# Loads at the start of a fused two-block kernel: first tile of x, constants, pooling matrices and one scale block in another order

## The chip, the cores and the metric

One core of one Trainium2 chip runs the whole program. The metric is device microseconds of one execution; lower is better. The engines are TensorE (PE, its weight loads PEld), VectorE (DVE), ScalarE (ACT), GpSimd (POOL) and SyncE (SP); SP, ACT and POOL issue DMAs.

## The reference

Two blocks follow each other on x of 256 tokens by 2048 channels, all in float32. The change lies in the first one, at its start:

```python
shift, scale, gate = ada_modulation(c, w_mod, b_mod)   # silu(c) @ w_mod + b_mod, split in three
h = rms_norm(x) * (1.0 + scale) + shift
u, g = jnp.split(h @ w_in, 2, axis=-1)
pooled = centred_window_mean(u_i, w) - u_i             # per group i, w in (2, 4, 8, 16)
y = einsum(pooled, w_grp) * pool_scale
x = x + gate * ((y * silu(g)) @ w_out)                 # then rms_norm(x) * final_norm_g
```

The second block is a gated delta net followed by a banded attention. Its masks, identity and triangular matrices are part of the constants that the change splits.

## The kernel before

**Layout.** Channels lie on the 128 partitions, so x is 16 tiles (`kt`) of 128 by 256. Every engine runs a list of instructions written out by hand; semaphores join them. An engine, and SP's list of DMA issues too, runs in order: an issue that waits holds up all issues behind it.

**Modulation.** A scale or shift of one tile needs a 1 MB block of `w_mod`. SP loads the blocks into `mod_ring` (four slots); DVE multiplies a block by silu(c) and sums it (L1658, `mod_column`), which raises `s_mod_used` and frees the slot. `scale_at` and `shift_at` are tables that give a block's place in the stream.

**First projection (u).** ACT scales tile kt of x by its scale (L1233, `modulated`, raises `s_hu`); PE multiplies it with two 512 KB weight pieces, half 0 and half 1, in `u_ring` (L797; eight slots, so tile kt reuses the slots of kt-4). `u_piece(kt, half)` on SP waits for `s_u_used[half]`, raised by PE when it has read the old piece. For tiles 0 to 3 PE leaves out one of the eight products of half 1 until the root of the mean square is known, because its sums share a bank (`row_sums`, then ACT's `rsqrt`, then `s_root`). So the first piece with half 1 that reuses a slot, `u_piece(4, 1)`, waits until after that root.

**Squares.** ACT squares x four tiles at a time (L1241), DVE adds and folds them (L1712), and PE sums them with the matrix of ones, a part of `consts`.

**What comes next.** ACT takes u out of PSUM (L1253, `u_by_token`), PE applies the pooling matrices `window` (L831, L833), ACT and DVE split the result in a high and a low part (L1263 `pooled_hi`, L1774 `pooled_lo`), and PE starts on the weight stream `raw`, which ACT (L1200) and DVE (L1688) split into `w_hi` and `w_lo`, eight slabs ahead. The stream of all later stages is the same loop. POOL loads `consts` after silu(c), `window` after the sum of squares (`s_stat`), then 32 gate blocks of 512 KB, x again (L580) and `w_ab`.

Of the kernel before, what the change touches and what calls it, by code (L numbers as in the profile page):

```python
# [21 lines left out]
P = 128  # L22
# [18 lines left out]
MASKED = -3e38  # L41
# [41 lines left out]
V_BMOD, V_PSC, V_FG, V_NW0, V_NW1, V_CONV = 0, 48, 64, 80, 96, 112  # L83
V_ONW, V_QNW, V_KNW, V_ALOG, V_DTB, V_END = 304, 305, 306, 307, 323, 339

C_ID, C_MASK, C_ONE, C_UP, C_BD, C_M1, C_M2, C_END = 0, 128, 256, 384, 640, 768, 896, 1024


class Num:
# [89 lines left out]
def scale_at(kt):  # L179

    return kt if kt < 5 else kt + 1 + max(kt - 6, 0) // 2
# [28 lines left out]
def program(nc, weights, mod_w, x_t, c_d, vecs_d, consts_d, window_d, w_ab_d, bias_d, out_d):  # L210
    ctx = ExitStack()
    with ctx:
# [10 lines left out]
        def sem(name):  # L223
            return ctx.enter_context(nc.semaphore(name))
# [16 lines left out]
        xres = at("xres", [P, KT, T], F32)  # L241
# [7 lines left out]
        vecs = at("vecs", [P, V_END], F32)  # L249
        consts = at("consts", [P, C_END], F32)  # L250
# [125 lines left out]
        s_mod = [sem(f"s_mod{i}") for i in range(MOD_SLOTS + 2)]  # L376
        s_mod_used = sem("s_mod_used")
        s_c = sem("s_c")
        s_gate_in = [sem(f"s_gate_in{i}") for i in range(6)]
        s_x_again = [sem(f"s_x_again{i}") for i in range(4)]  # L380
        s_u = [sem(f"s_u{i}") for i in range(U_SLOTS)]
# [106 lines left out]
        @block.sync  # L488
        def _(sp):
            sp.dma_start(c_all[:], c_d.to_broadcast([P, D])).then_inc(s_c, 16)  # L490
            sp.dma_start(vecs[:], vecs_d).then_inc(s_vec, 16)

            def mod_block(i):

                if 4 <= i < 26 or i >= 28:
                    sp.wait_ge(s_mod_used, mod_before(i) + 1)
                elif i >= 26:
                    sp.wait_ge(s_pool, 2 if i == 26 else 4)
                slot = MOD_SLOT[i]
                to = mod_ring[:, slot] if slot < MOD_SLOTS else mod_late[:, slot - MOD_SLOTS]  # L500
                sp.dma_start(to, mod_w[i]).then_inc(s_mod[slot], 16)

            def u_piece(kt, half):

                slot = 2 * (kt % 4) + half
                if kt >= 4:
                    sp.wait_ge(s_u_used[half], kt - 3)
                row = (2 * kt + half) * P
                sp.dma_start(u_ring[:, slot], weights[row:row + P, :]).then_inc(s_u[slot], 16)

            def land(q, slot):
                sp.dma_start(raw[:, slot], weights[bass.ds((q + U_PIECES).times(P).v, P), :]
                             ).then_inc(s_raw[slot], 16)

            def piece(q):

                if q >= RAW_SLOTS:
                    sp.wait_ge(s_lo, q - RAW_SLOTS + 1)
                land(Num(q), q % RAW_SLOTS)

            for kt in range(KT):
                if kt not in (5, 6):
                    mod_block(scale_at(kt))
                if kt < 4:
                    sp.dma_start(xres[:, 4 * kt:4 * kt + 4], x_t[:, 4 * kt:4 * kt + 4]).then_inc(s_x[kt], 16)
                if kt != 5:
                    u_piece(kt, 0)
                if kt == 4:
                    mod_block(shift_at(0))
                    mod_block(scale_at(5))  # L530
                    mod_block(scale_at(6))
                    u_piece(5, 0)
                u_piece(kt, 1)
                if kt in (7, 9, 11, 13):
                    mod_block(shift_at((kt - 5) // 2))
            for kt in range(5, 8):
                mod_block(shift_at(kt))
            for kt in (8, 9):
                mod_block(shift_at(kt))
            for q in range(8):  # L540
                piece(q)
            for kt in (10, 11):
                mod_block(shift_at(kt))
            for kt in range(12, KT):
                for q in (2 * kt - 16, 2 * kt - 15):
                    piece(q)
                mod_block(shift_at(kt))
            for q in range(16, 56):
                piece(q)

            def slabs_between(a, b):
                with sp.Fori(a // 4, b // 4) as i:
                    for k in range(4):
                        sp.wait_ge(s_lo, Num(k - 3, i, 4).v)
                        land(Num(k, i, 4), k)


            slabs_between(56, N_SLABS)
            for k in range(6):
                sp.wait_ge(s_y, k + 1)  # L560
                of = slice(k, k + 1) if k < 3 else slice(3, 4)
                at_ = slice(0, 2 * GC) if k < 3 else (slice(0, GC), slice(GC, GC + HALF), slice(GC + HALF, 2 * GC))[k - 3]
                y = vo[:, 4 * of.start:4 * of.stop].rearrange("p k t -> p (k t)")
                sp.dma_start(out_d[:, of.start, at_], y[:, at_]).then_inc(s_outs[k], 16)
            for k in range(6):
                sp.wait_ge(s_outs[k], 16)
# [3 lines left out]
        def _(pool):  # L570
# [1 line left out]
            pool.memset(small[:, 1:2], -0.5 * float(np.log(P))).then_inc(s_eps, 1)  # L572
            pool.memset(small[:, 2:3], P * EPS * EPS).then_inc(s_eps, 1)
            pool.wait_ge(s_silu_c, 1)
            pool.dma_start(consts[:], consts_d).then_inc(s_con, 16)
            pool.wait_ge(s_stat, 1)
            pool.dma_start(window[:], window_d).then_inc(s_window, 16)
            def x_again(j):

                pool.dma_start(xres[:, 4 * j:4 * j + 4], x_t[:, 4 * j:4 * j + 4]).then_inc(s_x_again[j], 16)  # L580
# [18 lines left out]
            for j in (2, 3):  # L599
                pool.wait_ge(s_gate, 29 + j)  # L600
                x_again(j)
            pool.wait_ge(s_opnd, O_Z)
            pool.dma_start(ab_raw[:], w_ab_d.rearrange("p k c -> p (k c)")).then_inc(s_ab, 16)

# [91 lines left out]
        def _(pe):  # L696
# [283 lines left out]
            def decay_and_beta_by_token():  # L980

                pe.wait_ge(s_ab_dve, 1)
                for half in range(2):
                    at_ = 1536 + half * 2 * HEADS
                    last = nc.tensor.transpose(misc[:, at_:at_ + 2 * HEADS],
                                               ab_c[0:2 * HEADS, half * P:(half + 1) * P],
                                               ident[0:2 * HEADS, 0:2 * HEADS])
                last.then_inc(s_ab_mm, 1)
# [197 lines left out]
        def _(act):  # L1186
# [41 lines left out]
            def modulated(kt):  # L1228

                act.wait_ge(s_mod_used, scale_at(kt) + 1)  # L1230
                if kt % 4 == 0:
                    act.wait_ge(s_x[kt // 4], 16)
                nc.scalar.activation(vo[:, kt], xres[:, kt], ACT.Copy, scale=modv[:, KT + kt:KT + kt + 1]  # L1233
                                     ).then_inc(own.up(s_hu), 1)
# [30 lines left out]
            def gate_g(j):  # L1265
# [2 lines left out]
                src = acc[:, j] if j < 2 else misc[:, (j - 2) * 2 * GC:(j - 1) * 2 * GC]  # L1268
                nc.scalar.activation(wide(vo, 4 * j), src, ACT.Silu).then_inc(own.up(s_silu_g), 1)

            act.wait_ge(s_c, 16)
            nc.scalar.activation(silu_b[:], c_all[:], ACT.Silu).then_inc(own.up(s_silu_c), 1)
            act.wait_ge(s_eps, 3)
            for kt in range(4):
                modulated(kt)
                squares(kt)
            modulated(4)
            act.wait_ge(s_stat, 1)
            rsqrt(roots[:], misc[:, 2 * GC:2 * GC + T + 2], s_root, scale=1.0 / D)
# [195 lines left out]
            def first_blocks(j):  # L1475

                for k in range(2):
                    act.wait_ge(s_lx[k], 16 * (j + 1))
                off_diagonal(C_M1)

            def solve_copies(j, step):
# [171 lines left out]
        def _(dve):  # L1653
# [355 lines left out]
            def log_decays(i):  # L2009

                dve.wait_ge(*own.last())
                dve.wait_ge(s_sums_b, 32 * (i + 1))
                add(rest[:], sums_b[:, 0, :, P - 1], less_sums[:, BATCH * i:BATCH * (i + 1)])
                for half in range(2):
                    for h in range(BATCH):
                        col = half * HEADS + BATCH * i + h
                        k = BATCH * T + h * P if half else h * T
                        nc.vector.scalar_tensor_tensor(out=dec_t[:, k:k + P], in0=consts[:, C_MASK:C_MASK + P],
                                                       scalar=less_sums[:, col:col + 1], in1=sums_b[:, half, h],
                                                       op0=ALU.add, op1=ALU.add).then_inc(own.up(s_dve), 1)  # L2020
                dve.wait_ge(*own.last())
                across = dec_t[:, 0:BATCH * T].rearrange("p (h t) -> p h t", h=BATCH)[:, :, P:T]
                add(across, sums_b[:, 1], rest[:].unsqueeze(2).to_broadcast([P, BATCH, P]), done=s_logs)
# [392 lines left out]
def build_consts():  # L2416
    r, c = np.arange(P)[:, None], np.arange(P)[None, :]
    one = np.ones((P, P))
    half, quarter = c // 64 == r // 64, c // 32 == r // 32
    return np.concatenate([r == c, (r > c) * MASKED, one, r <= c, one, quarter, half & ~quarter, ~half],  # L2420
                          axis=1).astype(np.float32)


# [25 lines left out]
```

## Time and profile before

| what | value |
|---|---|
| runs | 1360.09, 1361.77 (median), 1363.68 us |
| profiled execution | 1363.39 us, span 1361.6 us |
| granted TensorE clock, mean | 0.997 |
| PE busy | 1350.6 us (99%) |
| DVE busy | 989.6 us (73%) |
| ACT busy | 748.8 us (55%) |
| chain that ended last | PE 90%, DVE 5%, DMA 3% |
| HBM read | 301.41 MB |

Shares of busy time are means over stages with different limits, and a busy PE is not a PE at its peak, since the ends of matmuls are modelled. A stage is read by what ends the waits in it. In a timeline's row the bracket gives the engine's idle time ahead of the instruction and what ended it.

### The profile page before, as it was taken

The numbers are of one execution on the slowest core, as the hardware profiler recorded it, in microseconds if no ns is written. First come the engines' busy times: TensorE is split into PE (matmuls) and PEld (weight loads), VectorE is DVE, ScalarE is ACT, GpSimd is POOL, SyncE is SP. The second block draws the span as 40 slices with busy tenths as digits, with TensorE's granted clock in tenths as the row PEclk, the third lists the DMA queues.
The fourth block names the chain that finished last, engine by engine and source line by source line (L and its number), as shares of the span: only waits on it lengthen the run. The fifth ranks groups of instructions, "written<-read, shape, count | busy, mean of one in ns | idle before, by whom it ended". The sixth has DMA issues, their size and how long they took to land.

```text
span 1361.6 us, 20113 instructions
## 1 busy us (share of the span) xinstructions
PE 1350.6 (99%) x7631; PEld 1144.9 (84%) x7631; DVE 989.6 (73%) x1279; ACT 748.8 (55%) x984; POOL 91.0 (7%) x170
## 2 busy tenths in 40 slices
PE   8999999999999999999999999999999999999999
PEld 4445999988888888888999988888888888888887
DVE  3567999978679999899677668765576676666652
ACT  2214445455666566545788775467466566566431
POOL 0000022000001001010000000000023032000000
PEclk9999999999999999999999999999999999999999
DMA  9999999856576776574544756645767777755762
GB/s 381 414 417 359 362 362 409 312 194 199 172 255 197 238 241 228 179 271 142 192 155 155 220 192 218 206 160 187 216 212 227 205 237 217 209 194 171 231 192 87
DMA packets 107861, 320.48 MB, mean 235 GB/s; under 512 B 34992, under 2 KB 35392, under 8 KB 103296
## 3 DMA queue, kind: packets, MB, share of 16 engines
q1 hardware_dynamic: 67392, 261.30, 55.5%
q0 software_dynamic: 14976, 51.70, 11.1%
q10 hardware_dynamic: 25408, 6.29, 2.2%
q8 instruction: 60, 0.98, 0.3%
q14 instruction: 25, 0.20, 0.0%
HBM read 301.41 MB, written 19.94 MB: 236 GB/s over the span
## 4 chain that ended last, share of the span: by engine, by line
PE 90%; DVE 5%; DMA 3%; issue 1%; SPq 1%; ACT 0%; DVEq 0%; ACTq 0%
PE acc L772 36%; PE acc L774 18%; PE acc L714 4%; PE acc L715 4%; PE acc L716 4%; PE misc L797 3%; PE acc L797 3%; PE misc L1027 3%; DVE w_lo L1688 2%; PE acc L706 2%; PE acc L703 2%; PE acc L705 2%; DMA mod_ring<-mod_w 1%; DMA u_ring<-weights 1%; PE misc L706 1%; PE misc L705 1%
## 5 line engine op out<-in xcount | busy, mean ns | idle before, releaser
L772 PE MATMUL acc<-b_op,w_hi 128*128 128x512 f32 x1792 | 634.7, 398 | 2.1 <-DVE vo L1732 2.1
L1688 DVE TENSOR_TENSOR w_lo<-raw,w_hi 128x1024 fp32r<-128x1024 f32 x392 | 469.1, 1221 | 196.1 <-ACT w_hi L1200 192.5
L1200 ACT ACTIVATE w_hi<-raw 128x1024 fp32r<-128x1024 f32 x392 | 403.6, 1053 | 255.6 <-DMA raw<-weights 112.9
L774 PE MATMUL acc<-b_op,w_lo 128*128 128x256 f32 x1792 | 500.8, 279 | 0.0
L772 PEld LDWEIGHTS acc<-b_op,w_hi 128*128 128x128 f32 x1792 | 337.1, 188 | 80.7 <-DVE vo L1732 2.4
L774 PEld LDWEIGHTS acc<-b_op,w_lo 128*128 128x128 f32 x1792 | 338.5, 189 | 0.2
L772 PE MATMUL acc<-a_op,w_hi 128*128 128x512 f32 x512 | 179.2, 395 | 0.2 <-DVEq L1869 0.2
L774 PE MATMUL acc<-a_op,w_lo 128*128 128x256 f32 x512 | 142.7, 279 | 0.0
L772 PEld LDWEIGHTS acc<-a_op,w_hi 128*128 128x128 f32 x512 | 96.0, 187 | 22.5 <-DVEq L1869 0.5
L774 PEld LDWEIGHTS acc<-a_op,w_lo 128*128 128x128 f32 x512 | 96.5, 188 | 0.1
L1658 DVE CUSTOM_DVE_ANT_0 mod_ring<-mod_ring,silu_b,vecs 128x2048 f32<-128x2048 f32 x26 | 61.1, 2350 | 46.7 <-DMA mod_ring<-mod_w 46.7
L797 PE MATMUL acc<-u_ring,vo 128*128 128x512 f32 x128 | 59.6, 611 | 4.3 <-ACT vo L1233 2.2
L797 PE MATMUL misc<-u_ring,vo 128*128 128x512 f32 x128 | 57.5, 592 | 0.0
L797 PEld LDWEIGHTS acc<-u_ring,vo 128*128 128x128 f32 x128 | 24.4, 194 | 36.7 <-issue 31.4
L714 PE MATMUL acc<-w_hi,b_op 128*128 128x512 f32 x128 | 50.2, 392 | 0.0
L715 PE MATMUL acc<-w_lo,b_op 128*128 128x512 f32 x128 | 49.9, 390 | 0.0
L797 PEld LDWEIGHTS misc<-u_ring,vo 128*128 128x128 f32 x128 | 24.3, 190 | 30.4 <-issue 30.2
L716 PE MATMUL acc<-w_hi,b_op 128*128 128x512 f32 x128 | 49.8, 389 | 0.0
L714 PE MATMUL acc<-w_hi,a_op 128*128 128x512 f32 x124 | 48.3, 390 | 0.0
L715 PE MATMUL acc<-w_lo,a_op 128*128 128x512 f32 x124 | 48.3, 389 | 0.0
L716 PE MATMUL acc<-w_hi,a_op 128*128 128x512 f32 x124 | 48.2, 389 | 0.0
L1233 ACT ACTIVATE vo<-xres,modv 128x256 f32<-128x256 f32 x16 | 8.1, 508 | 64.2 <-DVE modv L1658 64.2
(285 smaller groups left out, 1896.0 us busy)
## 6 DMA issues: line engine op xcount, KB each, us to landing
raw<-weights SPq DMA_DIRECT2D x392, 512.0 KB, 4.5
mod_ring<-mod_w SPq DMA_DIRECT2D x26, 1024.0 KB, 12.5
u_ring<-weights SPq DMA_DIRECT2D x32, 512.0 KB, 10.8
gate_ring<-weights POOLq DMA_DIRECT2D x30, 512.0 KB, 8.6
mod_late<-mod_w SPq DMA_DIRECT2D x6, 1024.0 KB, 7.8
p_d<-p_tt ACTq DMA_DIRECT2D x4, 768.0 KB, 3.5
p_tt<-p_d ACTq DMA_DIRECT2D x16, 192.0 KB, 8.3
xres<-x_t SPq DMA_DIRECT2D x4, 512.0 KB, 15.9
```

The costliest lines, as they stand in the source:

```text
L705: nc.tensor.matmul(to, wh[:, ch], xl, start=False, stop=False, skip_group_check=True)
L706: last = nc.tensor.matmul(to, wl[:, ch], xh, start=False, stop=end and m % 2 == 1, skip_group_check=True)
L714: nc.tensor.matmul(to, xh[:, t], wh, start=kt == 0, stop=False)
L715: nc.tensor.matmul(to, xh[:, t], wl, start=False, stop=False)
L716: last = nc.tensor.matmul(to, xl[:, t], wh, start=False, stop=end)
L772: nc.tensor.matmul(to, w_hi[:, slot, ch], op[:, kt], start=kt == 0, stop=False, skip_group_check=True)
L774: last = nc.tensor.matmul(to[:, 0:T], w_lo[:, slot, ch], op[:, kt, 0:T], start=False, stop=kt == KT - 1, skip_group_check=True)
L797: last = nc.tensor.matmul(bank(2 * j + half), vo[:, kt, half * P:(half + 1) * P], u_ring[:, 2 * (kt % 4) + j // 2, j % 2 * GC:(j % 2 + 1) ...
L1027: last = nc.tensor.matmul(misc[:, k:k + P], tile_of(lhs, half, h), tile_of(rhs, half, h), start=True, stop=True)
L1200: nc.scalar.activation(w_hi[:, m.c % HL_SLOTS], raw[:, q.c % RAW_SLOTS], ACT.Copy).then_inc(own.up(s_hi), 1)
L1658: nc.vector.tensor_tensor_reduce(out=tile, in0=tile, in1=weight, scale=1.0, scalar=start, op0=ALU.mult, op1=ALU.add, accum_out=out).then_i ...
L1688: nc.vector.tensor_tensor(w_lo[:, slot], raw[:, q.c % RAW_SLOTS], w_hi[:, slot].bitcast(F32), ALU.subtract).then_inc(own.up(s_lo), 1)
```

## The change

Four loads move, and one of ACT's steps:

- SP loads the first tile of x alone (128 KB) and its three neighbours behind the second scale block. ACT waits for the first tile by a semaphore of its own.
- `vecs` (170 KB) is issued by ACT and not by SP.
- POOL loads only the ones of `consts` at the start (64 KB of 512), and the remaining 448 KB after its last reload of x, with a semaphore on which PE, ACT and DVE wait before their first use. `window` is loaded when eight tiles are modulated, not at the sum of squares.
- SP issues `scale_at(6)` behind `u_piece(5, 0)` and `u_piece(4, 1)`, and not ahead of them.
- ACT squares tiles 0 to 3 one step later each, so that `modulated` comes first.

```diff
             for kt in range(KT):
                 if kt not in (5, 6):
                     mod_block(scale_at(kt))
-                if kt < 4:
+                if kt == 0:
+                    sp.dma_start(xres[:, 0:1], x_t[:, 0:1]).then_inc(s_x_first, 16)
+                if kt == 1:
+                    sp.dma_start(xres[:, 1:4], x_t[:, 1:4]).then_inc(s_x[0], 16)
+                if 1 <= kt < 4:
                     sp.dma_start(xres[:, 4 * kt:4 * kt + 4], x_t[:, 4 * kt:4 * kt + 4]).then_inc(s_x[kt], 16)
                 if kt != 5:
                     u_piece(kt, 0)
                 if kt == 4:
                     mod_block(shift_at(0))
                     mod_block(scale_at(5))
-                    mod_block(scale_at(6))
                     u_piece(5, 0)
                 u_piece(kt, 1)
+                if kt == 4:
+                    mod_block(scale_at(6))
...
-            pool.dma_start(consts[:], consts_d).then_inc(s_con, 16)
-            pool.wait_ge(s_stat, 1)
+            pool.dma_start(consts[:, 0:P], consts_d[:, 0:P]).then_inc(s_con, 16)
+            pool.wait_ge(s_hu, 8)
             pool.dma_start(window[:], window_d).then_inc(s_window, 16)
...
                 x_again(j)
+            pool.dma_start(consts[:, P:C_END], consts_d[:, P:C_END]).then_inc(s_con_rest, 16)
...
+            act.dma_start(vecs[:], vecs_d).then_inc(s_vec, 16)
             act.wait_ge(s_c, 16)
...
-            for kt in range(4):
+            modulated(0)
+            for kt in range(1, 4):
                 modulated(kt)
-                squares(kt)
+                squares(kt - 1)
+            squares(3)
             modulated(4)
```

On SP, the issues of tiles 4 and 5 stood like this (the three blocks of `mod_w` in one row are the first shift and scales 5 and 6; the pieces behind them are (5, 0), (4, 1), (5, 1)):

```order
L501 DMA mod_ring<-mod_w 128x2048 [waits s_mod_used]
L509 DMA u_ring<-weights 128x1024 [waits s_u_used0]
L501 DMA mod_ring<-mod_w 128x2048 [waits s_mod_used] x3
L509 DMA u_ring<-weights 128x1024 [waits s_u_used0]
L509 DMA u_ring<-weights 128x1024 [waits s_u_used1] x2
```

and stand like this now:

```order
L502 DMA mod_ring<-mod_w 128x2048 [waits s_mod_used]
L510 DMA u_ring<-weights 128x1024 [waits s_u_used0]
L502 DMA mod_ring<-mod_w 128x2048 [waits s_mod_used] x2
L510 DMA u_ring<-weights 128x1024 [waits s_u_used0]
L510 DMA u_ring<-weights 128x1024 [waits s_u_used1]
L502 DMA mod_ring<-mod_w 128x2048 [waits s_mod_used]
L510 DMA u_ring<-weights 128x1024 [waits s_u_used1]
```

Scale block 6 moved from ahead of the first issue that waits for `s_u_used1` to behind it.

On ACT, the first tiles stood like this (`t_56` to `t_58` hold squares, `vo` the modulated tiles; `s_xq0` to `s_xq3` tell of x's four loads):

```order
L1233 ACTIVATE vo<-xres,modv 128x256 [waits s_xq0,s_mod_used,s_eps]
L1241 ACTIVATE t_56<-xres 128x1024 [waits s_xq0]
L1233 ACTIVATE vo<-xres,modv 128x256 [waits s_mod_used]
L1241 ACTIVATE t_57<-xres 128x1024 [waits s_xq1]
L1233 ACTIVATE vo<-xres,modv 128x256 [waits s_mod_used]
L1241 ACTIVATE t_58<-xres 128x1024 [waits s_xq2]
L1233 ACTIVATE vo<-xres,modv 128x256 [waits s_mod_used]
L1241 ACTIVATE t_57<-xres 128x1024 [waits s_dve,s_xq3]
L1233 ACTIVATE vo<-xres,modv 128x256 [waits s_xq1,s_mod_used]
```

and stand like this now:

```order
L1243 ACTIVATE vo<-xres,modv 128x256 [waits s_x_first,s_mod_used,s_eps]
L1243 ACTIVATE vo<-xres,modv 128x256 [waits s_xq0,s_mod_used]
L1251 ACTIVATE t_56<-xres 128x1024 [waits s_xq0]
L1243 ACTIVATE vo<-xres,modv 128x256 [waits s_mod_used]
L1251 ACTIVATE t_57<-xres 128x1024 [waits s_xq1]
L1243 ACTIVATE vo<-xres,modv 128x256 [waits s_mod_used]
L1251 ACTIVATE t_58<-xres 128x1024 [waits s_xq2]
L1251 ACTIVATE t_57<-xres 128x1024 [waits s_dve,s_xq3]
L1243 ACTIVATE vo<-xres,modv 128x256 [waits s_xq1,s_mod_used]
```

Each square moved behind the next tile's modulation, so that the last two squares stand together behind tile 3.

## Rows read from the trace of the kernel before

**Rows 1.** Busy time by stretch: engines' busy us (xcount), granted clock, DMA share, GB/s.

```profile
20.00:40.00 20.00, 19.89 (x49) 8.86 (x50) 12.08 (x12) 5.36 (x7) 0.00 (x0) 1.00 1.02 416
...
46.00:60.00 14.00, 11.99 (x25) 5.03 (x24) 5.23 (x6) 1.67 (x4) 0.00 (x0) 0.88 1.02 415
...
100.00:120.00 20.00, 20.00 (x48) 8.83 (x47) 14.74 (x17) 2.27 (x5) 0.49 (x1) 1.00 1.02 418
...
180.00:240.00 60.00, 60.00 (x502) 60.00 (x502) 56.22 (x74) 28.61 (x28) 13.23 (x25) 1.00 1.03 409
...
240.00:275.00 35.00, 34.82 (x230) 31.55 (x229) 33.47 (x46) 17.16 (x17) 2.65 (x5) 1.00 0.87 302
```

**Rows 2.** Timeline of SP's DMA issues: start, us, line, destination<-source, xcount.

```profile
20.82 11.53 SPq L501 DMA_DIRECT2D mod_ring<-mod_w  x3
...
32.39 13.95 SPq L509 DMA_DIRECT2D u_ring<-weights  x5
```

**Rows 3.** Waits of SP, 10 to 60 us: total, times, longest.

```profile
SPq L509 <- PE misc L797: 19.8, 3, 11.2
```

**Rows 4.** Timeline of PE in the first projection; in brackets idle and its releaser.

```profile
43.01 3.60 PE L797 MATMUL misc<-u_ring,vo 128*128 128x512 f32 x8
...
48.62 5.37 PE L797 MATMUL acc<-u_ring,vo 128*128 128x512 f32 x8 [2.01 <-DMA u_ring<-weights]
...
53.82 7.03 PE L797 MATMUL misc<-u_ring,vo 128*128 128x512 f32 x16
```

**Rows 5.** Timeline of DVE, 29 to 60 us.

```profile
29.62 2.35 DVE L1658 CUSTOM_DVE_ANT_0 mod_ring<-mod_ring,silu_b,vecs 128x2048 f32<-128x2048 f32 x1 [2.83 <-DMA mod_ring<-mod_w]
...
33.51 1.23 DVE L1712 TENSOR_TENSOR t<-t,t 128x1024 f32<-128x1024 f32 x1 [0.19 <-ACT t L1241]
...
35.96 2.35 DVE L1658 CUSTOM_DVE_ANT_0 mod_ring<-mod_ring,silu_b,vecs 128x2048 f32<-128x2048 f32 x1
...
39.70 2.35 DVE L1658 CUSTOM_DVE_ANT_0 mod_ring<-mod_ring,silu_b,vecs 128x2048 f32<-128x2048 f32 x1 [1.38 <-DMA mod_ring<-mod_w]
...
43.36 2.35 DVE L1658 CUSTOM_DVE_ANT_0 mod_ring<-mod_ring,silu_b,vecs 128x2048 f32<-128x2048 f32 x1 [1.29 <-DMA mod_ring<-mod_w]
...
46.73 2.35 DVE L1658 CUSTOM_DVE_ANT_0 mod_ring<-mod_ring,silu_b,vecs 128x2048 f32<-128x2048 f32 x1 [0.61 <-DMA mod_ring<-mod_w]
...
56.11 2.35 DVE L1658 CUSTOM_DVE_ANT_0 mod_ring<-mod_ring,silu_b,vecs 128x2048 f32<-128x2048 f32 x1 [6.62 <-DMA mod_ring<-mod_w]
```

**Rows 6.** Timeline of ACT, 32 to 39 us.

```profile
32.44 1.04 ACT L1241 ACTIVATE t<-xres 128x1024 f32<-128x1024 f32 x1
...
38.35 0.51 ACT L1233 ACTIVATE vo<-xres,modv 128x256 f32<-128x256 f32 x1 [4.88 <-DVE modv L1658]
```

**Rows 7.** DMA issues at 44 us: destination<-source, xcount, KB, us from issue to landing.

```profile
u_ring<-weights SPq DMA_DIRECT2D x1, 512.0 KB, 5.7
```

**Rows 8.** Landing of 512 KB pieces of the weight stream.

```profile
DMA to landing us min/median/max: 3.3/4.5/12.6
```

**Rows 9.** Timeline of ACT at the end of the first projection.

```profile
127.28 2.94 ACT L1200 ACTIVATE w_hi<-raw 128x1024 fp32r<-128x1024 f32 x3
...
131.41 1.27 ACT L1253 ACTIVATE u_tok<-misc,roots 128x512 f32<-128x512 f32 x2 [1.19 <-PE misc L797]
...
132.56 1.02 ACT L1263 ACTIVATE b_op<-acc 128x1024 fp32r<-128x1024 f32 x1
```

**Rows 10.** Timeline of DVE and PE at the same place.

```profile
133.62 1.23 DVE L1774 TENSOR_TENSOR b_op<-acc,b_op 128x1024 fp32r<-128x1024 f32 x1 [1.45 <-ACT b_op L1263]
...
136.68 0.37 PE L703 MATMUL acc<-a_op,w_hi 128*128 128x256 f32 x1
```

**Rows 11.** Timeline of all engines at 274 us.

```profile
273.14 1.66 DVE L1864 SCALAR_TENSOR_TENSOR xres<-acc,modv,xres 128x256 f32<-128x256 f32 x4
...
274.91 0.50 PE L772 MATMUL acc<-a_op,w_hi 128*128 128x512 f32 x1 [0.18 <-DVEq L1869]
```

**Rows 12.** First reader of the late constants: ns min/median/max, first and last start.

```profile
L985 PEld LDWEIGHTS misc<-consts,ab_c x2: 133/136/138, 372.5 to 372.6; 32*128 32x128 f32 x2
```

More of the change, by code:

```diff
@@ L84 @@
 V_ONW, V_QNW, V_KNW, V_ALOG, V_DTB, V_END = 304, 305, 306, 307, 323, 339
-C_ID, C_MASK, C_ONE, C_UP, C_BD, C_M1, C_M2, C_END = 0, 128, 256, 384, 640, 768, 896, 1024
+C_ONE, C_ID, C_MASK, C_UP, C_BD, C_M1, C_M2, C_END = 0, 128, 256, 384, 640, 768, 896, 1024
 class Num:
@@ L378, in program @@
         s_c = sem("s_c")
+        s_x_first = sem("s_x_first")
+        s_con_rest = sem("s_con_rest")
         s_gate_in = [sem(f"s_gate_in{i}") for i in range(6)]
@@ L490, in _ @@
             sp.dma_start(c_all[:], c_d.to_broadcast([P, D])).then_inc(s_c, 16)
-            sp.dma_start(vecs[:], vecs_d).then_inc(s_vec, 16)
             def mod_block(i):
@@ L982, in decay_and_beta_by_token @@
                 pe.wait_ge(s_ab_dve, 1)
+                pe.wait_ge(s_con_rest, 16)
                 for half in range(2):
@@ L1230, in modulated @@
                 act.wait_ge(s_mod_used, scale_at(kt) + 1)
-                if kt % 4 == 0:
+                if kt == 0:
+                    act.wait_ge(s_x_first, 16)
+                elif kt == 1 or kt % 4 == 0:
                     act.wait_ge(s_x[kt // 4], 16)
@@ L1478, in first_blocks @@
                     act.wait_ge(s_lx[k], 16 * (j + 1))
+                act.wait_ge(s_con_rest, 16)
                 off_diagonal(C_M1)
@@ L2011, in log_decays @@
                 dve.wait_ge(*own.last())
+                dve.wait_ge(s_con_rest, 16)
                 dve.wait_ge(s_sums_b, 32 * (i + 1))
@@ L2419, in build_consts @@
     half, quarter = c // 64 == r // 64, c // 32 == r // 32
-    return np.concatenate([r == c, (r > c) * MASKED, one, r <= c, one, quarter, half & ~quarter, ~half],
+    return np.concatenate([one, r == c, (r > c) * MASKED, r <= c, one, quarter, half & ~quarter, ~half],
                           axis=1).astype(np.float32)
```

## The prediction

> **What bounds the kernel now.** I read the busy time by stretch first. From 20 to 120 us the DMA engines are full in every slice of 20 us (share 1.02, 416 to 418 GB/s; the first and the last of five stand in [rows 1]), while PE is "busy" by modelled ends only. So the first projection is bound by bytes, and PE's matmuls run nearly level with them. From 180 to 275 DVE is busy 56.2 of 60 us and 33.5 of 35 [rows 1], and at 274.91 PE waits for DVE's sign-off (L1869) of the work that began at 273.14 [rows 11]. So PE, the busiest engine by the page, reaches 275 us no earlier than DVE does, and DVE runs there in one chain that begins with its step at 133.62, which waited 1.45 us for ACT [rows 10]. The time of the whole kernel moves with that step. Behind 275 us PE and DVE follow from each other, and nothing in the change touches that part but the late constants.
>
> What sets 133.62? ACT's three splits of the weight stream end at 127.28 + 2.94 = 130.22; ACT then idles 1.19 us until PE's last projection sums are there, at 131.41; `u_by_token` and `pooled_hi` follow, 1.15 and 1.06 us [rows 9, 10]. Two things meet there: the third split needs the fourth 512 KB piece of `raw`, the last of a full DMA stream, and 1.19 us later comes PE. A change that advances PE alone gains at most 1.19 us there; one that delays the stream by more than 1.19 us loses.
>
> **What PE gains.** In the views of PE and ACT the start has two losses: PE waits 2.01 us at 48.62 for `u_piece(5, 0)`, and its next group takes 5.37 us where 3.60 is normal [rows 4], at a granted clock of 0.88 in that stretch [rows 1]: part of it runs at 1.2 instead of 2.4 GHz. The earlier gains of the first x tile and the smaller constants end at tile 4. Scale 3 waits for its block, at 29.62 [rows 5]; with 448 KB less ahead of it (458,752 bytes by 416 GB/s, 1.10 us) it starts at 28.5 and ends at 30.9, and ACT's tile 3 is done at 31.5. But now squares 2 and 3, 1.04 us each [rows 6], both stand behind it. DVE can add the third square from 32.6 and the last from 34.0, not 33.51; folds follow, and scale 4 starts near 36.5, not 35.96 [rows 5]. So tile 4 is modulated half a microsecond later than at 38.35 [rows 6], and PE's group at 43.01, which also waits for the root behind that tile, starts there again, 43.0 to 43.5 [rows 4]. Nothing is won up to here, whatever lands sooner.
>
> From there PE does win. Piece (5, 0) no longer stands behind 1 MB of scale 6, 1.10 us of constants and `window`, and scale 5 arrives at 38.6 + 2.52 = 41.1 instead of 43.36. PE goes from 43.0 + 3.43 straight into tile 5: 2.01 of wait and about 1.8 of slow clock go, so what began at 53.82 begins near 50.0. PE is 3.8 us ahead and can stay so: tile 7's block lands at 56.11 [rows 5] and is modulated by 59, and PE wanted that tile only at 53.82 + 7.03 + 6.9 (two groups like that at 43.01) = 67.7.
>
> **What the DMA stream loses.** SP issues in order. It issued the first shift, scales 5 and 6 from 20.82 to 32.3 and then five pieces [rows 2]; between the first and the second of them it waited 11.2 us for PE [rows 3], since `u_piece(4, 1)` needs the group at 43.01: it went out at 44.06. In those 11.2 us the stream lived on what was issued already: scale 6 and piece (5, 0) land at 46.73 and 48.62 [rows 4, 5]. Now scale 6 is queued behind that waiting issue. What is out by then ends with piece (5, 0): shift at 39.70 - 1.10 = 38.6, scale 5 at 41.1, piece at 41.1 + 1.26 = 42.4. Then **the stream runs dry** until 44.06. A lone 512 KB piece lands 3.3 us after its issue at best [rows 8], so piece (4, 1) lands at 47.4 (before 44.06 + 5.7 = 49.8 [rows 7]), scale 6 at 49.9 (46.73 before), then three pieces of 1.26 at 53.7, and scale 7 at 56.2. Before, scale 7 landed at 56.11 [rows 5]. So all bytes that were taken out ahead of 44 us (constants 1.10, `window`) are spent as an idle queue: 0.1 us later in all.
>
> And `window` still has to come. It now goes when eight tiles are modulated, near 59 us, into a full stream. Its price: 557 KB by 416 GB/s is 1.34 us. In its old place it cost more: from 39.70 to 48.62 are 8.92 us [rows 4, 5] for two blocks of 2.52 and a piece of 1.26, which leaves 2.62. I take 2.0, between both: the old row is of the same transfer, but it holds a lag of single queues that the dry spell resets. The Trainium skill (DMA: Bandwidth & Descriptors, "Latency and other measured facts") says that two of the sixteen DMA engines are usually slower when GpSimd issues, and a load has landed only when all have; by that 2.62 would be right and the result 0.6 us later than mine, and by bytes alone 0.7 us earlier. The two rows named side with the page.
>
> Sum for the stream at its end: 0.1 + 2.0 = 2.1 us late (1.4 to 2.7).
>
> **Where the two meet.** ACT's third split ends at 130.22 + 2.1 = 132.3 (131.6 to 132.9); PE's sums are there by 131.41 - 3.8 = 127.6, so ACT goes on at 132.3 instead of 131.41: +0.9 us (+0.2 to +1.5). DVE's step at 133.62 moves with it, and its chain up to 274.91 has no idle time to take it up. PE, 3.8 us ahead, waits for the last `u_tok` instead. So the kernel ends 0.9 us later.
>
> **Other edits.** `vecs` from ACT: DVE waits longer for the first scale block, so nothing. The late constants: issued once the gates are done, near 274 us where DMA has room, and first read at 372.5 [rows 12]; their waits find them landed. If they came 90 us later, PE would stand still at the decays' transposition. Price 0.
>
> **Forecast.** The profiled execution (1363.39, span 1361.6) lies 1.6 above the median, so I add the step to the median: 1361.77 + 0.9 = **1362.7 us**, own range 1361.5 to 1363.6.
>
> **Rivals.**
> A, *the stream does not run dry*: PE releases the slots of (4, 1) by 40.3 us, or enough else is queued. Then the stream is 1.10 us early at its end, the third split ends at 129.1, ACT's two steps 131.3, and DVE's step at 133.62 comes 2.3 us sooner: 1359.5. For it: the full stream is seen everywhere else. Against: the root still comes with tile 4.
> B, *PE keeps its whole lead*: the fourth `raw` piece is not what ACT waits for and DVE catches up in 134 to 275. 3.8 us: 1358.0. Against: DVE's shares there.
> C, *slower: PE loses its clock at the new wait*. In the trace its first slab began 5.3 us after its last sums (136.68 after 131.41 [rows 9, 10]), for three pooling products; so PE, done with sums at 127.6, comes to the third near 131.1 and stands until `u_tok` is there, 132.3 + 1.15 = 133.5. After the 2.01 us wait at 48.62 its clock was 1.2 GHz for some time and it lost 1.8 us [rows 4]. One such fall uses up what PE has in hand against DVE (136.68 less DVE's 133.62 + 1.23 are 1.8 us [rows 10]); if it falls twice, PE reaches the half at 275 later than DVE and the kernel loses another 1.8 on top of 0.9 to 1.5: 1364.5 to 1365. It decides when PE loses over 2 us there. The Trainium skill (TensorE: Matmul & The Clock Gate, "HAM oscillation — how this bites in real kernels") says that a matmul engine which waits on loads between groups falls to its lower clock each time; the row at 48.62 agrees with one such fall, and by that rule one fall is likely here; two are not shown.
>
> **How the numbers follow.** Forecast 0.52, A 0.23, B 0.06, C 0.19. A measurement of this kernel can tell about 0.3% (4.1 us) from no change: B reaches nearly that far, C's far end nearly too. Faster by over 0.3% takes half of B and a tail of A: 0.07. Slower takes a tail of C and of the forecast: 0.07. Within 0.3%: 0.86. The range takes in A and C but for their ends: 1358.8 to 1365.2; 0.1 is left below and 0.08 above.
>
> **What would show it.** Right: a dip of the DMA share between 42 and 46 us, SP's wait for PE near 19 us, scale 6 used near 50, PE without the wait at 48 and clock 1.00 there; DVE idle for blocks up to the end; ACT without idle ahead of its last `u_by_token`, at 132 to 133; PE waiting a few us before the last pooling product. Wrong: DMA share 1.0 through 40 to 50 (A), DVE's step at 133.62 clearly sooner (A, B), PE's clock under 0.9 in 130 to 145 with PE late at 275 (C).

## The result, and the profile after

The changed kernel takes 1365.12 us (median of 11 runs, 1363.63 to 1368.25), the kernel before 1361.71 (11 runs beside it, 1360.09 to 1363.92). The ratio is 1.0026, with a 95% interval of 1.0018 to 1.0034: 2.5 to 4.6 us slower, 3.4 by the medians. I had forecast 1362.7 and no change that can be told. Most of the start went as forecast; the place where start and rest meet did not, and in the traces near half of the loss lies behind 275 us, where I had put nothing.

Busy time by stretch of the changed kernel, columns as in [rows 1] (the fourth stretch is ahead of 275 us):

```profile
40.00:46.00 6.00, 6.00 (x15) 2.58 (x14) 4.22 (x5) 3.85 (x6) 0.00 (x0) 1.00 0.35 124
46.00:60.00 14.00, 14.00 (x34) 6.20 (x33) 5.12 (x5) 1.02 (x2) 0.30 (x1) 1.00 1.02 416
...
130.00:146.00 16.00, 13.66 (x101) 13.46 (x100) 14.75 (x14) 11.53 (x14) 0.00 (x0) 0.89 0.87 326
...
240.00:275.00 35.00, 35.00 (x235) 32.05 (x234) 34.28 (x48) 17.37 (x17) 2.76 (x7) 1.00 0.88 311
```

The first of these stretches in the kernel before:

```profile
40.00:46.00 6.00, 6.00 (x15) 2.66 (x14) 4.71 (x5) 2.59 (x5) 0.53 (x1) 1.00 1.00 407
```

So the DMA queue, full there before, is now idle for two thirds of 40 to 46 us (0.35, 124 GB/s). PE's clock is 1.00 in 46 to 60 us (0.88 in [rows 1]) and falls at 130 to 146 instead. DVE still has no idle time to speak of ahead of 275 us (34.28 of 35). SP's timeline shows why the queue is idle, beside [rows 2, 3]:

```profile
25.45 19.07 SPq L510 DMA_DIRECT2D u_ring<-weights  x2
44.56 0.43 SPq L502 DMA_DIRECT2D mod_ring<-mod_w  x1
```

Two pieces take 19.07 us, since the second waits for PE; scale block 6 is issued only behind them, at 44.56. PE's timeline, answering [rows 4] and the last row of [rows 10]:

```profile
43.05 3.68 PE L804 MATMUL misc<-u_ring,vo 128*128 128x512 f32 x8
46.57 3.60 PE L804 MATMUL acc<-u_ring,vo 128*128 128x512 f32 x8
50.01 7.03 PE L804 MATMUL misc<-u_ring,vo 128*128 128x512 f32 x16
...
134.02 0.80 PE L838 MATMUL misc<-window,u_tok 128*128 128x136 f32 x2 [2.33 <-ACT u_tok L1263]
...
137.56 0.37 PE L710 MATMUL acc<-a_op,w_hi 128*128 128x256 f32 x1
```

The wait at 48.62 is gone, and PE is 3.8 us ahead at 50.01, to the tenth of what I had written. It then stands 2.33 us ahead of its last pooling products, as foreseen. DVE (beside [rows 5, 10]) and ACT (beside [rows 9]):

```profile
50.17 2.35 DVE L1672 CUSTOM_DVE_ANT_0 mod_ring<-mod_ring,silu_b,vecs 128x2048 f32<-128x2048 f32 x1 [5.78 <-DMA mod_ring<-mod_w]
...
70.43 2.35 DVE L1672 CUSTOM_DVE_ANT_0 mod_ring<-mod_ring,silu_b,vecs 128x2048 f32<-128x2048 f32 x1 [3.47 <-DMA mod_ring<-mod_w]
...
134.91 1.23 DVE L1788 TENSOR_TENSOR b_op<-acc,b_op 128x1024 fp32r<-128x1024 f32 x1 [0.77 <-ACT b_op L1273]
```

```profile
130.54 1.06 ACT L1208 ACTIVATE w_hi<-raw 128x1024 fp32r<-128x1024 f32 x1 [0.54 <-DMA raw<-weights]
131.75 1.06 ACT L1208 ACTIVATE w_hi<-raw 128x1024 fp32r<-128x1024 f32 x1 [0.15 <-DMA raw<-weights]
132.72 1.25 ACT L1263 ACTIVATE u_tok<-misc,roots 128x512 f32<-128x512 f32 x2
```

ACT's splits now wait for the stream, and `u_by_token` follows them without idle time. DVE's step (its first `pooled_lo`) is 1.29 us later than in [rows 10]. Yet the two profiled executions differ by 2.0 us, and the medians by 3.4. That gap was the first thing to explain.

### The profile page after: what moved, and what is told of

Same layout as the page of the kernel before. It is cut to its first block, busy times and chain, and to the rows that moved or that the text cites. A ratio compares the mean times of both kernels' runs of the same rounds, so it can differ in the third digit from the quotient of the medians.

```text
span 1363.4 us, 20117 instructions
## 1 busy us (share of the span) xinstructions
PE 1351.4 (99%) x7631; PEld 1145.5 (84%) x7631; DVE 988.9 (73%) x1279; ACT 749.1 (55%) x984; POOL 91.2 (7%) x171
## 4 chain that ended last, share of the span: by engine, by line
PE 78%; DVE 11%; DMA 7%; issue 1%; ACT 1%; SPq 1%; DVEq 0%; ACTq 0%
PE acc L779 32%; PE acc L781 16%; DMA mod_ring<-mod_w 6%; PE acc L721 4%; PE acc L723 4%; PE acc L722 4%; DVE w_lo L1702 4%; PE misc L1035 3%; PE acc L713 2%; PE acc L710 2%; PE acc L712 2%; DMA raw<-weights 2%; DVE t L1978 1%; PE misc L713 1%; PE misc L712 1%
```

## Experiments

**Theory 1:** the end of the weight stream sets DVE's step, the step sets the end of slab 48 (a slab is one piece of the weight stream; this one is the first behind the sign-off at 275 us, [rows 11], DVE's signal that it has read a group of PE's sums), and all parts of the change act through the stream. **Rivals:** PE's own waits and its clock, the late constants near 275 us, and PE's pace behind 275 us.

### Single parts, and the kernel before again

`b_again` is the kernel before, unchanged:

> The kernel before once more, unchanged, for a second trace. The first one lies 1.7 us above the median of its runs, the profiled execution of the changed kernel 0.3 above its own; so the two traces differ by 2.0 us where the medians differ by 3.4. Theory 1 (the start alone costs): the second trace shows the weight slabs from 275 us on at the same pace as the first one (24 slabs of 2.77 us each, then 2.83), and the 1.7 us lie before 275. Theory 2 (pace): the slabs between 275 and 640 run at another mix of 2.77 and 2.83 us in each execution, and 1 to 2 us between executions of one kernel come from that, not from the start.

Its timelines of PE and ACT, against [rows 4, 9]:

```profile
48.76 3.67 PE L797 MATMUL acc<-u_ring,vo 128*128 128x512 f32 x8 [2.31 <-DMA u_ring<-weights]
```

```profile
129.07 1.06 ACT L1200 ACTIVATE w_hi<-raw 128x1024 fp32r<-128x1024 f32 x1 [0.20 <-DMA raw<-weights]
130.03 1.25 ACT L1253 ACTIVATE u_tok<-misc,roots 128x512 f32<-128x512 f32 x2
```

PE waits for `u_piece(5, 0)` again, even longer, but its clock does not fall: the group takes 3.67 us, not 5.37. So PE's sums come sooner, and ACT's 1.19 us of idle time, on which my forecast rested, is not there. DVE's step is at 132.22, and the execution took 1359.99 us. The idle time that I had read belongs to an execution in which the clock fell. The pace behind 275 us is the same in both traces, as theory 1 wanted; yet of the 3.4 us between them 2.0 lie ahead of the end of slab 48 and 1.4 behind it, where neither theory had put a difference other than the pace.

`e1_scale6_ahead` changes one line's place in the changed kernel:

```diff
                     u_piece(5, 0)
+                    mod_block(scale_at(6))
                 u_piece(kt, 1)
-                if kt == 4:
-                    mod_block(scale_at(6))
```

> The changed kernel with one difference: scale block 6 is issued behind u_piece(5, 0) but ahead of u_piece(4, 1), so that something is queued while SP waits for PE. Theory 1 (the dry stretch of the DMA queue is what costs): DMA share between 40 and 46 us back near 1.0, PE's gain at tile 5 kept (no wait near 48), the last shift blocks 2 to 3 us sooner than in the changed kernel, DVE's first pooled_lo at 133.0 to 134.0 instead of 134.91, and the kernel at 1361 to 1362.5. Rival (the stream's end isn't what costs; the rest of the change does, such as the late constants or PE's pace behind 275 us): the queue is filled all the same, but the time stays at 1364.5 to 1365.5.

1364.35 us (11 runs), 1.0017 of before (1.0008 to 1.0025). The queue is better filled, but not full, and the step comes 1.7 us sooner. Stretches, then DVE:

```profile
40.00:46.00 6.00, 6.00 (x15) 2.56 (x14) 4.32 (x5) 3.76 (x6) 0.00 (x0) 1.00 0.79 297
```

```profile
133.19 1.23 DVE L1787 TENSOR_TENSOR b_op<-acc,b_op 128x1024 fp32r<-128x1024 f32 x1 [0.77 <-ACT b_op L1272]
```

Beside the kernel before, the loss by the medians falls from 3.4 to 2.3 us, less than theory 1 wanted: some other part costs too.

`e2_reorder_alone` is the same move of scale block 6 made in the kernel before and nothing else (the line goes from ahead of `u_piece(5, 0)` to behind `u_piece(kt, 1)`).

> The kernel before with the move of scale block 6 behind u_piece(5, 0) and u_piece(4, 1) alone; constants, pooling matrices, x and squares as before. Theory 1: the queue runs dry here too, but later and for less (448 KB of constants and the pooling matrices still lie ahead: the pieces issued end near 45 and not 42.4), so the stream's end is about 1.5 us later than before, DVE's first pooled_lo 133.9 to 134.5, the kernel 1362.0 to 1363. Rival A (the whole loss is in this move): 1364.5 to 1365.5. Rival B (the move costs nothing by itself): 1361.0 to 1362, or 1 to 2 us faster if PE's earlier tile 5 counts.

1363.45 us beside 1362.01 of before, 1.0008 (1.0000 to 1.0017); the queue has an idle stretch here too, and the step is at 133.36, half a us sooner than theory 1 had it, while the median lies half a us above its range:

```profile
40.00:46.00 6.00, 6.00 (x15) 2.64 (x14) 4.57 (x5) 2.81 (x5) 0.32 (x1) 1.00 0.77 277
```

`e3_constants_early` is the changed kernel with the rest of the constants at the start:

```diff
             pool.dma_start(consts[:, 0:P], consts_d[:, 0:P]).then_inc(s_con, 16)
+            pool.dma_start(consts[:, P:C_END], consts_d[:, P:C_END]).then_inc(s_con_rest, 16)
...
-            pool.dma_start(consts[:, P:C_END], consts_d[:, P:C_END]).then_inc(s_con_rest, 16)
```

> The changed kernel with the remaining 448 KB of constants issued right behind the ones, at the start, as before the change, so that nothing is added near 275 us. Theory 1: 1.1 us more of bytes ahead of the wait means a dry stretch shorter by 1.1 us and the same end of the stream; the time stays at 1364.5 to 1365.5. Rival (the late load collides with the reload of x and the weight slabs near 275 to 290 us): 0.7 to 2 us come back, 1363 to 1364.3.

1366.43 us (6 runs), 1.0032 (1.0020 to 1.0044): later by 1.3 than the changed kernel, step at 136.29. Both expectations fall here. Taking the load near 275 us away gives nothing back; and bytes at the start do cost, since SP's waiting issue moved with them (45.27 instead of 44.19), so the idle stretch did not shrink.

### The pooling matrices, and combinations

`e4_window_early` (changed kernel):

```diff
-            pool.wait_ge(s_hu, 8)
+            pool.wait_ge(s_stat, 1)
             pool.dma_start(window[:], window_d).then_inc(s_window, 16)
```

> The changed kernel with the pooling matrices issued at the sum of squares again, near 43 us, where its DMA queue runs dry. Theory 1 (the end of the weight stream sets the time): these 557 KB move in the idle stretch and not in the full stream behind 59 us, so the stream ends 1.3 to 2.6 us sooner than in the changed kernel, DVE's first pooled_lo at 132.5 to 133.6 instead of 134.91, and the median 1362.5 to 1364. Rival (the stream's end isn't it; PE's clock fall at its wait before the last pooling product is): that wait stays, and so does the time, 1364.5 to 1365.5.

1364.84 us, 1.0019 (1.0010 to 1.0028). The step is at 133.59, as theory 1 wanted, 1.2 us sooner than the mean of the changed kernel's traces. The median is at the rival's place, but the kernel before is slower beside this run too (1362.73, against 1361.71 beside the changed kernel): the loss by the medians falls from 3.4 to 2.1 us, which is what theory 1 wanted of it. PE's waits from 120 to 280 us show where a lead of PE goes:

```profile
PE misc L838 <- ACT u_tok L1263: 1.6, 1, 1.6
PE acc L710 <- DVEq L1861: 1.3, 1, 1.3
```

PE's first slab was 2.7 us sooner than in the changed kernel, and 1.3 of it went into a wait for DVE's sign-off between slabs 32 and 40. There DVE decides, and the rest of PE's lead has no worth by itself.

`e5_window_and_scale6` has the edits of both `e1` and `e4`:

> The changed kernel with both: the pooling matrices at the sum of squares, and scale block 6 ahead of u_piece(4, 1). Theory 1: no dry stretch to speak of, 448 KB less in the stream than before the change; its end is up to 1.1 us sooner than in the kernel before, DVE's first pooled_lo at 131.3 to 132.5, and the median 1360 to 1361.5, against 1362.0 of before. Rival (PE's lead makes its own loss: it waits for the last u_tok and for DVE's sign-offs and falls to the lower clock, or its pace behind 275 us is the slower one): 1362.5 to 1364.

1362.87 us beside 1362.73, 0.9999 (0.9990 to 1.0008); step at 132.53. With these two edits taken back the loss is gone: this interval is clear of the changed kernel's, while those of `e1` and `e4` still overlap with it. But nothing is won, although 448 KB less stand in the stream: the median is at the rival's place, and PE again waits 1.5 us for DVE's sign-off.

`e6_act_order` is `e5` with ACT's order changed:

```diff
-            hi_parts(Num(1), 3)
+            hi_parts(Num(1), 1)
             u_by_token(3)
+            hi_parts(Num(2), 2)
```

> As the kernel with both, and ACT takes the last u out of PSUM ahead of its splits 2 and 3 of the weight stream, not behind them, since PE's sums are there 3 us sooner. Theory 1: the last pooling products no longer wait for the third split, PE's first slab 1 to 3 us sooner, DVE's first pooled_lo 0.5 to 1 us sooner; DVE's chain sets the time, so the median is 0.5 to 1 us below that kernel's. Rival (PE sets it): 1 to 3 us below.

The step came 0.9 us sooner (131.59), but the median is 1364.19 (1360.59 to 1368.96), 1.0008 (0.9996 to 1.0020), where both expectations had it fall: inconclusive.

`e7_constants_alone` is the kernel before with the late constants alone:

> The kernel before with the late constants alone: the ones at the start, the other 448 KB behind the last reload of x; all else as before the change. Theory 1: 1.1 us less of bytes in a stream that is full up to its end. In executions in which PE keeps its clock after its wait for u_piece(5, 0) all of it counts (1.1 us), in those in which it falls the sums of PE end last and little counts; a median of 1360.8 to 1361.6, against 1362.0 of before. Rival (the late load costs near 275 us what it gains at the start): 1361.8 to 1363.

1361.70 us beside 1362.73, 0.9995 (0.9986 to 1.0004), step at 130.75. Its PE timeline, against the 43.01 of [rows 4]:

```profile
41.54 3.60 PE L799 MATMUL misc<-u_ring,vo 128*128 128x512 f32 x8
```

Here the smaller constants do bring PE's group forward, by 1.0 to 1.5 us (it starts at 42.55 to 43.01 in the five traces of before); in the four of the changed kernel it starts at 42.38 to 43.07. Something else in the change took that back.

### The start edits

`e8_start_alone` is the kernel before with `vecs` from ACT, the first tile of x alone, and the later squares:

> The kernel before with the edits at the very start alone: vecs issued by ACT, the first tile of x by itself, squares one step later; constants, pooling matrices and scale block 6 as before. By the traces so far c_all lands 1.1 us later where vecs is issued beside it (6.4 to 6.7 against 5.1 to 5.6 us) and the first shift block 0.7 us later than in the kernel with late constants alone. Theory 1: stream 0.5 to 0.9 us later up to its end, DVE's first pooled_lo 0.5 to 0.9 later than in an execution of before with the same clock, the median 0.3 to 1.0 us above that of before. Rival (nothing, as I forecast for these edits): within 0.3 us of before.

1363.92 us beside 1362.15, 1.0007 (0.9997 to 1.0016), step at 133.16. That is 1.26 us later than in before without a fall of the clock (131.90, the mean of three traces, below), more than the 0.5 to 0.9 of theory 1; the medians lie 1.8 us apart, and the interval of the ratio still touches none. The stretch that shows it, and two of DVE's scale blocks (3 and 4) beside the 29.62 and 35.96 of [rows 5]:

```profile
46.00:60.00 14.00, 12.43 (x30) 5.26 (x29) 5.86 (x8) 1.92 (x4) 0.00 (x0) 1.00 1.00 388
```

```profile
29.90 2.35 DVE L1667 CUSTOM_DVE_ANT_0 mod_ring<-mod_ring,silu_b,vecs 128x2048 f32<-128x2048 f32 x1 [1.21 <-DMA mod_ring<-mod_w]
37.44 2.34 DVE L1667 CUSTOM_DVE_ANT_0 mod_ring<-mod_ring,silu_b,vecs 128x2048 f32<-128x2048 f32 x1
```

388 GB/s where before moves 415 to 419. `u_piece(4, 1)` is issued at 45.06 here, at 43.60 to 44.06 in the five traces of before, and at 42.59 in `e7`. Scale block 3 is used 0.3 us later than in [rows 5], block 4 1.5 us later: the squares between them, two in a row on ACT, hold back tile 4 and with it the root on which SP's queue waits. The other 0.3 us come earlier: up to 40 us 15.36 MB have moved here, 15.49 to 15.53 in three traces of before. `c_all` landing later (6.36 us) can be the cause of that part at most, not of the whole as I took it for; `vecs`, the first tile and the squares were not run apart.

`e9_constants_and_scale6` is `e7` with scale block 6 between the two pieces:

> The kernel before with the late constants, and scale block 6 between u_piece(5, 0) and u_piece(4, 1): no start edits, pooling matrices in the old place. Theory 1: stream as with the late constants alone or up to 0.8 us later (a short dry stretch), no wait of PE near 48 us and no fall of its clock there, so that the slower executions of before with a lower clock are gone: 1360.5 to 1361.8, against 1361.7 with the constants alone. Rival (PE's lead is given back at DVE's sign-offs, and every delay of the stream counts): 1361.8 to 1363.

1361.16 us (1359.98 to 1362.95) beside 1362.15, 0.9994 (0.9984 to 1.0003): the lowest median of all, not told from before. Step at 131.31; no wait near 48 us, as theory 1 wanted; of PE's lead of 4.1 us over [rows 10] at its first slab, 1.6 goes into the wait for one sign-off:

```profile
238.09 0.39 PE L705 MATMUL acc<-b_op,w_hi 128*128 128x256 f32 x1 [1.58 <-DVEq L1851]
```

### More traces of both kernels

> The kernel before, a third trace. Two paces of PE were seen in joined weight slabs, 2.77 and 2.83 us each, in slabs 48 to 71 (278 to 343 us) and 209 to 232 (824 to 890 us); the two traces of before show the faster one in both stretches, seven of eight changed kernels the slower one in the first and six in the second. Theory P (the pace is drawn anew in each execution): one of the two stretches at 2.83 here in about two of three traces. Theory Q (it belongs to the kernel): 2.77 in both again, and 1 to 2.5 us of the measured loss lie there.

> The changed kernel once more, for a second trace. Stream and chain again as in the first: DVE's first pooled_lo at 134.5 to 136, slab 48 ended 143.6 to 144.7 us later. Theory P: the pace in slabs 48 to 71 or 209 to 232 may be the other one. Theory Q: 2.83 us in the first stretch and 2.77 in the second, as in the first trace.

> The kernel before, a fourth trace. Three traces gave 276 to 278 us for the end of slab 48 and 1083.0 to 1086.4 us from there to the last slab. Theory P (what lies behind slab 48 is drawn anew in each execution): again 1083 to 1087.5, spread as in the changed kernel; slab 48 near 276.0 where PE's clock does not fall at 48 us, near 278.0 where it does. Theory Q (the part behind belongs to the kernel): 1083 to 1085 in most traces of before.

> The changed kernel, a third trace. Two traces gave 278.2 and 278.6 us for the end of slab 48 and 1085.7 and 1087.4 us from there to the last slab. Theory P: slab 48 at 278.0 to 278.8 again, the rest anywhere from 1083 to 1087.5. Theory Q: the rest 1085.5 or more in every trace.

> The kernel before, a fifth trace: as the fourth. Together the five show in how many executions PE's clock falls at its wait for u_piece(5, 0), by one of three so far, and whether ACT idles ahead of its last u_by_token only in those.

> The changed kernel, a fourth trace: as the third. Theory 1 wants in every trace of it the idle DMA queue from 42 to 46 us, one fall of PE's clock at its last pooling products, and DVE's first pooled_lo at 134.5 to 135.3.

All times in us from the traces; slab ends are PE's signals that it has read a slab, and the program's end is the last change of the semaphore that counts them, 0.85 us behind the profile's span:

| trace | clock falls at 48 us | DVE's step | slab 48 ends | from there to the program's end |
|---|---|---|---|---|
| before, first | yes | 133.62 | 277.97 | 1084.48 |
| b_again | no | 132.22 | 276.01 | 1083.03 |
| b_third | no | 131.77 | 275.94 | 1086.43 |
| b_fourth | yes | 133.18 | 277.63 | 1084.81 |
| b_fifth | no | 131.72 | 276.96 | 1085.44 |
| after, first | no wait | 134.91 | 278.55 | 1085.67 |
| a_again | no wait | 134.66 | 278.22 | 1087.37 |
| a_third | no wait | 135.15 | 279.70 | 1085.58 |
| a_fourth | no wait | 134.29 | 277.77 | 1086.78 |

The fourth trace of before repeats the first: PE at 48 us, and ACT's idle time behind its three splits.

```profile
48.18 5.37 PE L797 MATMUL acc<-u_ring,vo 128*128 128x512 f32 x8 [2.00 <-DMA u_ring<-weights]
```

```profile
126.84 2.94 ACT L1200 ACTIVATE w_hi<-raw 128x1024 fp32r<-128x1024 f32 x3
130.97 1.27 ACT L1253 ACTIVATE u_tok<-misc,roots 128x512 f32<-128x512 f32 x2 [1.19 <-PE misc L797]
```

So the 1.19 us exist exactly in the two of five executions in which the clock falls. In the other three the stream already sets the step. From step to slab 48 it takes 143.5 to 145.2 us in these nine traces and in those of `e1` to `e9`, while the step itself ranges from 130.75 to 136.29: theory 1 holds for this chain. PE is close behind DVE on it: in `b_again`, `b_third`, `e7` and two of the four traces of the changed kernel it waits for nothing between its first slab and slab 48. By slab 48 the changed kernel is 1.66 us later (means 276.90 and 278.56). The other 1.5 us of the means lie behind it (1084.84 and 1086.35), where single executions of the kernel before alone differ by 3.4. Theory P is shown as far as the pace goes: `b_third` has the slower pace with the same instructions as `b_again`, and `a_fourth`, of the changed kernel and on the same chip as `b_third`, has the faster one. Stretch 275 to 345 us of `b_again`, of `b_third`, and of `a_fourth`:

```profile
275.00:345.00 70.00, 70.00 (x403) 61.59 (x402) 53.70 (x76) 39.96 (x57) 0.00 (x0) 1.00 0.61 202
```

```profile
275.00:345.00 70.00, 70.00 (x398) 60.88 (x397) 52.78 (x75) 38.87 (x56) 0.00 (x0) 1.00 0.60 199
```

```profile
275.00:345.00 70.00, 70.00 (x403) 61.68 (x403) 53.93 (x75) 38.18 (x54) 0.00 (x0) 1.00 0.64 209
```

403 matmuls against 398 in the same time: 2.773 and 2.827 us per slab.

But the pace is not all. By PE's signals, the nine traces differ behind slab 48 in three places, and elsewhere by at most 0.25 us a stretch: from slab 48 to 72 (67.5 or 68.6 us) and from 208 to 233 (69.8 to 71.1), which is the pace, and from 160 to 184 (100.6 to 103.2). There, near 640 us, PE waits once for DVE, and its clock may fall behind that wait. PE's waits from 630 to 645 us in the first trace of before and in `a_fourth`:

```profile
PE acc L772 <- DVE vo L1732: 2.1, 1, 2.1
```

```profile
PE acc L779 <- DVE vo L1746: 3.1, 1, 3.1
```

The wait is 2.0 or 2.1 us in all five traces of before and 2.4 to 3.1 in all four of the changed kernel. Of the 1.5 us, 0.9 lie in that stretch, 0.7 of them in the longer wait, and 0.55 where the pace is drawn. So theory Q (the part behind slab 48 belongs to the kernel), whose ranges the last column mostly meets, is not borne out for the pace, but it is for this wait, as far as the traces go: the wait is 2.4 us or more in all kernels that load the constants in two parts but `e9` (2.0), and 2.0 or 2.1 in `e2` and `e8`, which load them at once. The place of the late load is not the reason, since `e3`, with both loads at the start, waits 2.5. Why DVE comes later there was not found; and whether the mean of the rest differs, or five and four traces just fell so, stays open.

## Why the prediction was wrong

**Right:** PE's 3.8 us; the 19 us wait of SP and the dry stretch; scale 6 used near 50 us (50.17); PE's wait before the last pooling products (2.33); ACT without idle time ahead of its last `u_by_token`; the late constants at no price near 275 us. Late constants and the move of scale block 6 together I had at +0.1 us for the stream. Alone they move the step, against 131.90 (the mean of before without a fall), by -1.15 (`e7`) and +1.46 (`e2`), together +0.3.

**The step that failed is "Where the two meet".** I let 1.19 us of the stream's delay vanish in ACT's idle time [rows 9]. That idle time belongs to executions with a fallen clock, two of five. I had counted the fall itself as a loss that goes (1.8 us), and saw that the profiled execution lay 1.6 us above the median, but then added the step to the median and kept the slack. Without the fall the step is 1.5 us sooner (131.90 against 133.40) and nothing absorbs the stream. The length alone would not have told me: `b_third` and `b_fifth` are as long (1363.31 and 1363.33 us) without that fall, by what lies behind slab 48. With my own 2.1 us for the stream, the median and no slack, the forecast would have been 1363.9.

**A term put at nothing.** I had written that behind 275 us "nothing in the change touches that part but the late constants", and given these price 0. Of the 3.2 us between the means of the traces 1.5 lie there, 0.7 of it in PE's longer wait near 640 us. Why DVE is later there stays open.

**Mis-sized terms of the sum.** Start edits: forecast 0, measured +1.26 at the step (`e8`, one trace, as for each of these terms but `window`). I had seen that later squares eat the earlier tiles, but compared with the kernel before; the smaller constants alone bring SP's waiting issue to 42.59, and each microsecond by which the squares delay it is one of idle queue (argued from `e7` and `e8`; no run has those two edits alone). `window`: forecast 2.0, measured 1.16 at the step (134.75, the mean of after, less 133.59 of `e4`); in DVE's rows the block behind it comes 1.63 us later (70.43, at 68.80 in `b_again`), of which 0.27 were there already at scale 7 (56.49 and 56.22). The end of 1.34 us by bytes was the better one, and no row shows the lag of single queues for which I went above it. The sentence of the Trainium skill that I had set beside it (DMA: Bandwidth & Descriptors, "Latency and other measured facts") spoke for 2.62; these rows speak against that for this transfer. The sum of the four, -1.15 + 1.46 + 1.26 + 1.16, is 2.7 us; the step moved by 2.85 from 131.90, by 2.25 from the mean of all five traces of before. That the four simply add up is not shown.

**Rivals.** A fell: the queue ran dry in all four traces. B fell: PE's 3.8 us are gone at its first slab (137.56, [rows 10] 136.68), and where it kept a lead (`e1`, `e2`, `e4`, `e5`, `e6`, `e9`), it waited 1.3 to 1.8 us for a sign-off of DVE. C had the slower end, but not its cause: a fall at the last pooling products shows in two of four traces (clock 0.89), while `a_third` reads

```profile
130.00:146.00 16.00, 13.59 (x113) 13.19 (x112) 14.71 (x15) 11.93 (x16) 0.00 (x0) 1.00 0.90 333
```

and its slab 48 ends later still (279.70). PE had the time to spare: in the two traces without the fall it waits 1.1 and 0.9 us for DVE's sign-off, in the two with it not at all. The time lies just inside my wide range, near the end that I had set for C, and within 0.3%. That was luck: C's cause did not act, and the 0.86 rested on a slack that most executions lack.

## What to carry to other kernels

Idle time that could absorb a delay counts only if it is there in several executions: ask first whether an event that comes in some of them, here a fall of the clock, made the slack. In a queue that issues in order, price an edit by when its waiting issue goes out, not only by the bytes ahead of it; a large load that needs no one belongs ahead of the issue that waits. And an edit that is covered today (the later squares) can spend what another edit of the same change gains.

## What the runs showed of the hardware

Whether PE's clock falls to 1.2 GHz after a wait near 2 us was not decided by the length of the wait: at 48 us it fell after 2.00 and 2.01 us and kept 2.4 GHz after 1.80, 1.99 and 2.31. The Trainium skill (TensorE: Matmul & The Clock Gate, "HAM oscillation — how this bites in real kernels") describes a kernel that falls at each of its waits on loads; the waits that it draws are longer, and at the one at 48 us here it was two of five. At 640 us the clock held behind 3.1 us in `e7` and fell behind 2.1 in `b_third`. One such fall at 48 us took 1.7 us (5.37 against 3.67), and the 77 executions of before timed beside `e1` to `e9` part by their mean granted clock: median 1361.2 where it is 1.000 (34 of them), 1363.2 where it is lower. A second place where it falls in some executions and not in others lies at 640 us, behind a wait of PE for DVE. That stretch in `b_again` and in the first trace of before:

```profile
632.00:652.00 20.00, 17.91 (x121) 16.10 (x120) 18.91 (x27) 16.60 (x27) 0.00 (x0) 1.00 0.57 183
```

```profile
632.00:652.00 20.00, 17.90 (x110) 15.89 (x109) 17.59 (x25) 14.32 (x20) 0.00 (x0) 0.91 0.49 157
```

And the same matmuls ran at one of two steady paces, 0.3466 or 0.3535 us for a pair of 512 and 256 columns, for 20 slabs and more, at full granted clock both times. What sets the pace was not found.
